# The first head's gates of a gated recurrence, computed within the attention's steps

**Profiler page.** How to read it: one execution, slowest core, us unless ns; L and a number is a source line. 1 busy time by engine, 2 the same in 40 slices (tenths; PEclk the granted TensorE clock), 3 DMA queues, 4 the chain that set the end, 5 groups by cost and what they waited for, 6 DMA issues and landing times.

```text
span 1287.2 us, 18035 instructions; the slowest of 8 cores (1273.1 to 1287.2 us)
## 1 busy us (share of the span) xinstructions
PE 1185.0 (92%) x7168; PEld 581.5 (45%) x7168; DVE 803.6 (62%) x1307; ACT 534.7 (42%) x935; POOL 215.4 (17%) x215
## 2 busy tenths in 40 slices
PE   4788995698897898999999999999999999999997
PEld 3444472354544454444444444444444444444443
DVE  6875662787788625344444449986365746553688
ACT  2477865475858347322222226751312020213232
POOL 0000000424251401244444440000000000000000
PEclk9899997789998998999999999999999999999999
DMA  9625210110203405733333329034422223210122
GB/s 223 181 81 151 80 35 1 17 26 9 34 1 62 119 1 95 192 70 71 70 70 70 70 99 243 2 58 74 66 33 33 34 45 54 33 33 1 49 99 114
DMA packets 43511, 90.12 MB, mean 70 GB/s; under 512 B 2722, under 2 KB 25634, under 8 KB 41764
## 3 DMA queue, kind: packets, MB, share of 16 engines
q0 software_dynamic: 30768, 39.85, 19.8%
q1 hardware_dynamic: 12660, 49.14, 10.9%
HBM read 115.71 MB, written 13.11 MB: 100 GB/s over the span
## 4 chain that ended last, share of the span: by engine, by line
PE 77%; ACT 9%; DVE 8%; DMA 4%; issue 2%; SPq 0%; DVEq 0%; POOL 0%; ACTq 0%
PE pp L1091 17%; PE pp L1102 16%; PE pp L1052 13%; PE pp L1057 6%; PE pp L841 6%; ACT big L1112 4%; PE pp L741 4%; PE pp L1074 3%; PE pp L838 2%; ACT big L1232 2%; PE pp L795 2%; DVE big L1551 2%; DVE big L1412 2%; DMA big<-nab 1%; DVE big L1572 1%
## 5 line engine op out<-in xcount | busy, mean ns | idle before, releaser
L1112 ACT ACTIVATE big<-pp 128x512 f32<-128x512 f32 (+6 forms) x486 | 321.8, 684 | 630.0 <-PE pp L1091 264.9
L1412 DVE TENSOR_TENSOR big<-pp,big 128x512 f32<-128x512 f32 (+2 forms) x480 | 319.4, 672 | 322.6 <-PE pp L1057 133.9
L1091 PE MATMUL pp<-big 128*128 128x512 bf16 x1024 | 224.0, 379 | 0.3 <-ACT big L1112 0.3
L1102 PE MATMUL pp<-big 128*128 128x512 bf16 x1024 | 222.5, 379 | 0.0
L1052 PE MATMUL pp<-big 128*128 128x512 bf16 x768 | 183.5, 382 | 1.2 <-ACT big L1112 1.2
L1102 PEld LDWEIGHTS pp<-big 128*128 128x128 bf16 x1024 | 100.2, 98 | 120.8
L1091 PEld LDWEIGHTS pp<-big 128*128 128x128 bf16 x1024 | 99.7, 98 | 118.4 <-ACT big L1112 0.5
L841 PE MATMUL pp<-big 128*128 128x512 bf16 x512 | 127.8, 402 | 10.6 <-ACT big L1112 10.6
L1052 PEld LDWEIGHTS pp<-big 128*128 128x128 bf16 x768 | 75.5, 98 | 93.1 <-issue 4.9
L1057 PE MATMUL pp<-big 128*128 128x512 bf16 x384 | 99.1, 381 | 0.0
L625 POOL TENSOR_TENSOR big<-big 128x512 bf16<-128x512 f32 (+1 forms) x64 | 71.1, 1134 | 70.0 <-DVE big L1572 69.9
(11 more groups left out here) (118 smaller groups left out, 1099.6 us busy)
## 6 DMA issues: line engine op xcount, KB each, us to landing
big<-x SPq DMA_DIRECT2D x32, 512.0 KB, 6.6
big<-w_ff POOLq DMA_DIRECT2D x16, 1024.0 KB, 8.6
y<-big SPq DMA_DIRECT2D x25, 512.0 KB, 2.6
big<-nab SPq DMA_DIRECT2D x8, 1232.0 KB, 5.9
big<-w_mg POOLq DMA_DIRECT2D x8, 768.0 KB, 7.3
big<-y SPq DMA_DIRECT2D x9, 512.0 KB, 15.6
big<-w_hgs POOLq DMA_DIRECT2D x16, 256.0 KB, 4.0
big<-lnp SPq DMA_DIRECT2D x6, 512.0 KB, 7.1
```

The costliest lines, as they stand in the source:

```text
L1091: pe.go(e.matmul(out=bk, lhsT=w1[g % 2][:, kc, fb * 128:(fb + 1) * 128], rhs=x1T[:, kc, tb * 512:(tb + 1) * 512], start=(kc == 0), stop=(k ...
L1102: pe.go(e.matmul(out=bk, lhsT=hT[g_ % 3][:, fb, i * 128:(i + 1) * 128], rhs=w2[g_ % 3][:, fb, hf * 512:(hf + 1) * 512], start=(g_ == g and ...
L1112: act.go(e.activation(out=out, in_=in_, func=func, scale=scale), s)
L1412: dve.go(e.tensor_tensor(out=out, in0=in0, in1=in1, op=op), s)
```

**Timings so far.**

- time, median of 3 runs: 1284.39 us (1282.24 to 1286.5)
- profiled execution, its own time: 1288.26 us
- its span, slowest core: 1287.2 us (cores 1273.1 to 1287.2)
- TensorE busy: 1185.0 us (92%)
- VectorE busy: 803.6 us (62%)
- ScalarE busy: 534.7 us (42%)
- GpSimd busy: 215.4 us (17%)

**Reference program.**

```python
proj = x @ w_in[l]                       # x: (8, 2048, 1024)
# branch A: neighbourhood attention, 8 heads of 64, 8 x 16 window on a grid of 32 x 64
s = einsum(q, k) * scale;  s = where(valid, s + bias, -inf);  p = softmax(s);  o = p @ v
# branch B: gated recurrence in both directions, 4 heads of 128, chunks of 64
f = lb + (1 - lb) * sigmoid(fpre);  k = (1 - lb) * sigmoid(-fpre);  g = log(f)
b = cumsum(g, within the chunk)
o = tril(q e^b (k e^-b)^T) v + (q e^b) S
S = e^(b_last) S + (k e^(b_last - b))^T v
# branch C: attention over 256 memory tokens
merged = sum(sigmoid(gate_b) * (y_b @ w_b));  x = LN(alpha*x + merged @ w_out)
x = LN(alpha*x + relu(x @ w_ff1)^2 @ w_ff2)
```

**Change tried.** The first head's gate projections (`hf`, `hb`) become attention groups: steps 4 to 7 hold four groups each in place of two. Their results are put out raw by VectorE, and in step 8 ScalarE takes the sigmoid of both directions; logarithm, scan, exponentials and key products follow in steps 9 to 15, the backward direction first (`FIRST`). Step 16 takes two value groups of the next pair of heads, which stood in the first head's output stage. Tables 2 to 7 are made in steps 1, 3, 4, 6, 8 and 10. The attention's buffers are laid out anew, so that its work and the recurrence's first arrays lie side by side; the weights of the gates are loaded earlier, those of the values later.

```diff
+        gates0 = [("hf", 0, n) for n in range(4)] + [("hb", 0, n) for n in (2, 3, 0, 1)]
+        values = [("hv", 0, x) for x in range(8)] + [("hv", 1, 0), ("hv", 1, 1)]
+        late_groups = [([late[2 * n]], [late[2 * n + 1]]) for n in range(4)]
+        late_groups += [([later[2 * n], gates0[2 * n]], [later[2 * n + 1], gates0[2 * n + 1]]) for n in range(4)]
+        late_groups += [([later[2 * n]], [later[2 * n + 1]]) for n in range(4, 8)]
+        late_groups += [([values[2 * n]], [values[2 * n + 1]]) for n in range(4)] + [(values[8:10], [])]
...
-        hg_late_v = {("beta", 0): (0, 1), ("alpha", 1): (2, 3), ("beta", 1): (4, 5), ("alpha", 2): (6, 7)}
+        hg_late_v = {("alpha", 1): (2, 3), ("beta", 1): (4, 5), ("alpha", 2): (6, 7)}
...
             pool.wait_ge(p_naw, na_group("v", 3, 3) + 1)
-            pool.dma(whv.rearrange("p c n -> p (c n)"), w_hgv_d, d_whv)
-            pool.wait_ge(p_sc, 48)
             for kind in (HGF, HGB, HGQ, HGO):
                 pool.dma(whs[kind].rearrange("p c n -> p (c n)"), w_hgs_d[0, kind], d_whs[kind])
+            pool.wait_ge(p_naw, na_group("k", 3, 1) + 1)
+            pool.dma(whv.rearrange("p c n -> p (c n)"), w_hgv_d, d_whv)
...
-                if n == 16:
-                    for x in hg_first[0:3]:
-                        hg_proj(x[1], x[2], x[3])
-                for g in gs[0:1]:
+                for g in ga:
                     na_proj(*g)
...
-            for x in hg_first[3:]:
-                hg_proj(x[1], x[2], x[3])
-            pe.wait_ge(v_yna, 16)
-            pe.wait_ge(v_nae, 32)
+            pe.wait_ge(v_nae, NLATE)
             hg_T(0, 0)
...
-                if n in (0, 1, 4, 5, 8, 9):
-                    na_table(2 + n // 4 * 2 + n % 4)
+                if n in (1, 3, 4, 6, 8, 10):
+                    na_table({1: 2, 3: 3, 4: 4, 6: 5, 8: 6, 10: 7}[n])
+                if n == 8:
+                    hg_sigmoids()
+                elif n == 9:
+                    for qr in (2, 3, 0, 1):
+                        hg_G(0, 1, qr)
+                elif n == 10:
+                    hg_X(0, 1, 1)
+                    hg_E(0, 1, 1)
+                elif n == 11:
+                    hg_X(0, 1, 0)
+                    hg_E(0, 1, 0)
+                elif n == 12:
+                    for qr in range(4):
+                        hg_G(0, 0, qr)
+                elif n == 13:
+                    hg_X(0, 0, 0)
+                    hg_E(0, 0, 0)
+                elif n == 14:
+                    hg_X(0, 0, 1)
+                elif n == 15:
+                    hg_E(0, 0, 1)
...
-            for n in range(4):
-                hg_evict(HGF, 0, n)
-            for n in (2, 3, 0, 1):
-                hg_evict(HGB, 0, n)
-            for k, (d, j) in enumerate(HALVES):
-                hg_G(0, d, 2 * j)
-                hg_G(0, d, 2 * j + 1)
...
+                if kind in ("hf", "hb"):
+                    dve.go(e.tensor_copy(out=Q(sF[kind == "hb"], x), in_=bk), v_nae)
+                    return
...
+                if n == 14:
+                    hg_kt(0, 0, 0)
...
+                elif n == 9:
+                    hg_scan(0, 1, 1)
+                elif n == 10:
+                    hg_scan(0, 1, 0)
+                    hg_kt(0, 1, 1)
+                elif n == 11:
+                    hg_kt(0, 1, 0)
+                elif n == 12:
+                    hg_scan(0, 0, 0)
+                elif n == 13:
+                    hg_scan(0, 0, 1)
+                elif n == 15:
+                    hg_kt(0, 0, 1)
```

More of the change, by code:

```diff
@@ L207, in build_program @@
         y_memT = A.at(RB + 32 * KB, [128, 4, T], BF16)
[L209 to L225, removed]
+        qT = [A.at(RC + o * KB, [128, T], BF16) for o in (0, 72)]
+        kT = [A.at(RC + o * KB, [128, T], BF16) for o in (4, 76)]
+        wqk = [[A.at(RC + (o + 4 * i) * KB, [128, 8, 256], BF16) for i in range(2)] for o in (16, 8)]
+        wnv = A.at(RC + 24 * KB, [128, 8, 512], BF16)
+        vaug = A.at(RC + 80 * KB, [128, 16, 512], BF16)
+        vone = A.at(RC + 106 * KB, [128, 64], BF16)
+        nraw = A.at(RC + 96 * KB, [128, NTR * 112], F32)
+        x0p = [A.at(RC + (40 + 2 * k) * KB, [128, 8, 128], BF16) for k in range(4)]
+        rowgb, rowone = A.at(RC + 48 * KB, [1, 2, D], F32), A.at(RC + 32 * KB, [1, 128], F32)
+        nb = Bump(A, RB + 16 * KB, RB + 48 * KB)
+        Pt = [[nb.alloc([128, 2, 15 * QW[k]], BF16) for k in range(4)] for _ in range(3)]
+        EB = [A.at(RC + 56 * KB, [128, 2, NTR, 112], BF16), nb.alloc([128, 2, NTR, 112], BF16)]
         nh = Bump(A, cb.top, 12 * KB)
@@ L312, in build_program @@
         p_sc, a_pT, v_P, p_blk, p_av = (sem(n) for n in ("p_sc", "a_pT", "v_P", "p_blk", "p_av"))
-        a_lnD, a_rcn, v_yna, v_x0p = (sem(n) for n in ("a_lnD", "a_rcn", "v_yna", "v_x0p"))
+        a_lnD, a_rcn, v_yna, v_x0p, a_sg = (sem(n) for n in ("a_lnD", "a_rcn", "v_yna", "v_x0p", "a_sg"))
         d_whs, d_whv = [sem(f"d_whs{i}") for i in range(4)], sem("d_whv")
@@ L356, in build_program @@
         late = [("q", 3, 0), ("k", 3, 0), ("v", 3, 0), ("v", 3, 1), ("v", 3, 2), ("v", 3, 3), ("q", 3, 1), ("k", 3, 1)]
-        late += [(kd, tb, x) for x in (2, 3) for tb in range(4) for kd in "qk"]
+        later = [(kd, tb, x) for x in (2, 3) for tb in range(4) for kd in "qk"]
+        gates0 = [("hf", 0, n) for n in range(4)] + [("hb", 0, n) for n in (2, 3, 0, 1)]
[4 more added lines that the diff above has]
+        late_groups += [([values[2 * n]], [values[2 * n + 1]]) for n in range(4)] + [(values[8:10], [])]
+        late = [g for a, b in late_groups for g in a + b]
         na_order = [("q", 0, 0), ("k", 0, 0), ("q", 0, 1), ("k", 0, 1)] + [x[1:] for x in start_order if x[0] == "p"]
         NEARLY = len(na_order)
-        late += [("hv", 0, x) for x in range(8)]
+        NLATE = len(late)
         na_order += late
@@ L393, in av_count @@
             return m if not na_parts(m)[1] else 0
-        def step_groups(n):
-            return late[2 * n:2 * n + 2]
         def four(kind, h):
@@ L403, in build_program @@
         HALVES = [(0, 0), (1, 1), (1, 0), (0, 1)]
+        FIRST = [(1, 1), (1, 0), (0, 0), (0, 1)]
         def half_no(h, d, j):
-            return 4 * h + HALVES.index((d, j)) + 1
+            return 4 * h + (HALVES if h else FIRST).index((d, j)) + 1
         def half_done(kind, h, j):
             return max(hg_index(kind, h, 2 * j), hg_index(kind, h, 2 * j + 1)) + 1
-        hg_late_v = {("beta", 0): (0, 1), ("alpha", 1): (2, 3), ("beta", 1): (4, 5), ("alpha", 2): (6, 7)}
+        hg_late_v = {("alpha", 1): (2, 3), ("beta", 1): (4, 5), ("alpha", 2): (6, 7)}
         def hg_alpha(h):
@@ L438, in hg_beta @@
             return four(HGO, h) + [("p", "v", 1, n) for n in hg_late_v.get(("beta", h), ())]
-        hg_first = four(HGF, 0) + [("p", HGB, 0, n) for n in (2, 3, 0, 1)]
-        hg_groups = hg_first + [x for h in range(4) for x in hg_alpha(h) + hg_beta(h) if x[0] == "p"]
+        hg_groups = [x for h in range(4) for x in hg_alpha(h) + hg_beta(h) if x[0] == "p"]
         hg_place = {x[1:]: k for k, x in enumerate(hg_groups)}
@@ L575, in pool_program @@
             pool.dma(wqk[0][1].rearrange("p c n -> p (c n)"), w_qk_d[0, 1], d_wqk[0])
+            pool.go(e.memset(scanm, 1.0), g_scm)
+            pool.wait_ge(g_scm, 1)
+            pool.go(e.memset(scanm.rearrange("p (c s) -> p c s", c=16)[:, :, 0:1], 0.0), g_scm)
             pool.dma(wnv.rearrange("p c n -> p (c n)"), w_nv_d, d_wnv)
@@ L581, in pool_program @@
             pool.wait_ge(p_naw, na_group("v", 3, 3) + 1)
-            pool.dma(whv.rearrange("p c n -> p (c n)"), w_hgv_d, d_whv)
-            pool.wait_ge(p_sc, 48)
             for kind in (HGF, HGB, HGQ, HGO):
                 pool.dma(whs[kind].rearrange("p c n -> p (c n)"), w_hgs_d[0, kind], d_whs[kind])
+            pool.wait_ge(p_naw, na_group("k", 3, 1) + 1)
+            pool.dma(whv.rearrange("p c n -> p (c n)"), w_hgv_d, d_whv)
             def load_w(kind, h):
-                pool.wait_ge(p_hgw, hg_index(kind, h - 1, 3) + 1)
+                if h == 1 and kind in (HGF, HGB):
+                    pool.wait_ge(p_naw, max(na_group("hf" if kind == HGF else "hb", 0, n) for n in range(4)) + 1)
+                else:
+                    pool.wait_ge(p_hgw, hg_index(kind, h - 1, 3) + 1)
                 pool.dma(whs[kind].rearrange("p c n -> p (c n)"), w_hgs_d[h, kind], d_whs[kind])
@@ L599, in hg_eT @@
                                       in_=src[:, 16 * t:16 * t + 16, :]), g_eT)
+            load_w(HGF, 1)
+            load_w(HGB, 1)
+            for d, j in FIRST:
+                hg_eT(0, d, j)
             pool.wait_ge(v_yna, 16)
[L602 to L606, removed]
             for h in range(4):
                 if h == 0:
-                    load_w(HGF, 1)
-                if h < 3:
+                    pass
+                elif h < 3:
                     load_w(HGB, h + 1)
@@ L627, in pool_program @@
```

(112 more changed lines are left out.)

**Predicted.** The prediction took TensorE to set the pace in and around the attention's sixteen steps. Its terms, -34 - 3 - 4 + 14 + 12, summed to -15 us, or 1269 us, with a range from 1256 to 1281.

**Effect.** Change in run time: -0.82%.

The changed kernel takes 1275.32 us (median); the kernel before, run beside it, 1284.58 us. The ratio is 0.9918, with a 95% interval of 0.9895 to 0.9942: faster by 9.3 us in the medians and by about 10.5 us by the ratio, where 15 were forecast. A few executions are slow, by 4 to 10%, at a lower granted clock on the cores of one die, and since they count in the medians but not in the ratios, kernels are compared here by their ratios.

A forecast was written before the change was run, and what follows sets the result against it.

The forecast's parts named there:

- The seam between attention and recurrence: From 192 to 234 us, behind the attention's steps: of 42 us some 8 remain, 34 us go.
- Steps 8 to 15 as ScalarE's: Attention steps 8 to 15: ScalarE gets some 21 us more work, the 49 us stage becomes 61 to 62, 12 us lost.
- The spread of the bias tables over later steps: Before step 4: spreading the tables takes away a 4.37 us wait for a table's load, gaining 4 us.
- Eight gate groups in steps 4 to 7: Steps 4 to 7, TensorE full: eight groups of 2.0 us cost 16 us, less 1.3 us idle, so 14 lost.
- Two value groups out of the first head's output stage: First head's output stage: two value groups leave it, gaining about 3 us more.
- The way to the slower side: Last eight steps pay inserted ScalarE and VectorE work in full (21 + 14 us); about 1290 us; chance of slower 0.09.

**Why the prediction was right, and where it missed.**

The main cause of the gain is the one that was forecast. The stretch from step 12 of the attention to the second transposes of the recurrence's keys fell from 64.6 to 33.7 us, by 30.9, because projections, sigmoid, logarithm, scan and exponentials of the first head no longer stand between the attention and the recurrence. The two traces show this by stages; no run moved that work alone. Most of it is paid back: steps 4 to 7 grew by 20.1 us and steps 8 to 11 by 8.0. With 3.3 us from steps 0 to 3 the balance is about 7 us by the stages, and 9 to 11 in the time (ratio 0.9918). The time, 1275.32 us, lies within the stated 1256 to 1281, 6 us above the likeliest value of 1269. Part of that closeness is luck: the terms of the forecast add up to -15 us and their stages measured about -7, and some 3 us of gain in the later heads, which the forecast does not speak of, lie between.

- **The seam between attention and recurrence, -34 forecast.** TensorE worked 19.89 of 42 us there before; 8 were to remain. Measured, from step 12 on: -30.9. Right in kind, 3 us too large.
- **Steps 8 to 15 as ScalarE's, +12 forecast.** The sum of ScalarE's added work, 21 us against 13 idle, gave the right order: measured +8.0, all in steps 8 to 11 (steps 12 to 14 took 18.4 us against 18.1). There ScalarE was busy 32.47 of 33.7 us, and one block in step 8 (a table, two loads of function tables and the sigmoids, 8.7 us) made TensorE stand for 5.26 us and then run a group at half clock. With that one table made in step 7 these steps fell from 33.4 to 30.9 us; the whole time, 1275.47 us, did not show it. The two terms together, -22 forecast and -22.9 measured, agree because their misses cancel.
- **The spread of the bias tables over later steps, -4 forecast.** ScalarE's wait of 4.37 us for a table in step 1 is gone (it was the longest of the cores; the others had 2.3 to 3.1), and steps 0 to 3 fell by 3.3 us. With the spread alone in the kernel before, the time fell by about 3.6 us (ratio 0.9972), after some 1.3 us had been paid back in steps 4 to 7.
- **Eight gate groups in steps 4 to 7, +14 forecast. This step failed by the most.** It priced TensorE's groups alone, 16 us less 1.3 idle (which makes 14.7 and was carried as 14); measured: +20.1. The price of the groups was right, even high: with the late load out of the way the steps grew by 12.6 us, to 37.9. What the forecast left out is the loads that the change moves. For the gates to be projected there, their weights, and with them the q and output-gate weights and the values', are loaded while the attention's bias table 4 is on its way, and the spread has this load start only when table 3 is done in step 3. On the slowest core it took 13.6 us; ScalarE, in order, waited 7.91 us with the next exponentials behind, TensorE stood 4.6 us, and the two groups that followed took 2.6 us more at half clock: 7.2 us. Two kernels showed this from both sides. With table 4 made one step later, the loads unchanged, the four steps took 37.9 us and the kernel 1272.33; with 1.5 MB of those weights loaded after the fourth gate group, the tables unchanged, the load took 5.5 us, the wait was gone, the steps took 37.9 us and the kernel 1270.89. Their ratios to the kernel before are 0.987 and 0.9868, against 0.9918 with the wait: it cost about 6 us. That this is also the distance between forecast and result is partly chance, as the other terms missed too.
- **Two value groups out of the first head's output stage, -3 forecast.** This step failed too: taking them out gave nothing. From the outputs to the next head's third transposes it took 41.2 us with them and 41.6 without. The two groups took 1.92 us each, yet TensorE's busy time fell only from 36.4 to 35.4 us on core 5, as the granted clock went from 1.00 to 0.92, and a wait of 2.6 us for VectorE has come. Before, three of the eight cores had this lower clock there (and took 42.9 us); after, all eight have it. The groups seem to have filled a wait; no run put them back.
- **The way to the slower side,** ScalarE and VectorE paying the inserted work in full in the last eight steps, did not come: VectorE was busy 22.34 of 33.7 us in steps 8 to 11, TensorE's waits there were for ScalarE, and steps 12 to 14 grew by 0.3 us.

On the shared transfers the Trainium skill's page "DMA: Bandwidth & Descriptors", section "Issuing engines are not separate DMA queues", says that transfers started from the sync and GpSimd engines run on the same 16 DMA engines and interleave. This case agrees: the table's load, on the sync engine's queue, took 13.6 us beside the weights on GpSimd's queue, and 5.5 us without them.

**What to carry to other kernels.**

Work that is moved earlier brings its loads with it: list the transfers that will then be in flight, and look whose deadline falls among them, not only which engine has room. In an engine that works in order, a preparation whose result is needed only four steps later may hold up the step at hand; move it back to where its input has surely landed. Work that fills an idle stretch ahead of a stage is worth about that stretch, but work taken out of a stage that waits for another engine may give nothing, as the two value groups did here.

**What the runs showed of the hardware.**

TensorE's granted clock fell from 1.0 to 0.5, from 2.4 to 1.2 GHz, behind the gaps that cost time here. On all eight cores of the changed kernel, the next group of eight took 3.3 to 3.6 us in place of 1.9, both behind the wait for table 4 (gaps of 3.25 to 4.68 us) and behind ScalarE's block in step 8 (5.26 us). The length of the gap alone does not tell whether the clock falls. In the kernel before, a gap of 3.04 us on core 1 was followed by a group of 1.90 us, at full clock, and one of 1.35 us on core 7, in the same step, by a group of 3.42 us. With the gap of 5.26 us cut to 3.12 us, by making table 6 a step earlier, the mean granted clock of steps 8 to 11 rose from 0.90 to 0.94 only.

A change of ScalarE's function tables cost 1.28 us here and no more: the instruction before the load ends at 164.94 us, the load starts at 164.96, and the next instruction at 166.25. The Trainium skill's page "ScalarE: Activation LUTs", section "What ACT_TABLE_LOAD costs", gives about 1.28 us for the load, which agrees, and about 1.38 us for a drain beside it, which does not show in this trace; here the measurement decides.
